# A 25th weight slot, in memory that intermediate buffers, routing weights and embedding tokens share

**Profiler page.** The page is one execution under the profiler, slowest core; times in us unless marked ns, Lnnn a source line. Parts: engine busy times, 40 slices in busy tenths (PEclk is TensorE's granted clock), DMA queues, the critical chain, the costliest instruction groups (busy, mean ns, idle before and its releaser), DMA issues.

```text
span 1072.7 us, 23735 instructions
## 1 busy us (share of the span) xinstructions
PE 1021.8 (95%) x10409; PEld 798.8 (74%) x10409; DVE 372.9 (35%) x877; ACT 336.4 (31%) x885; POOL 69.0 (6%) x97
## 2 busy tenths in 40 slices
PE   9999999999999999898676999999999999999998
PEld 6788888888888885353332688888888888877787
DVE  3465565565633144011000525513000110075551
ACT  3446456456446322011000231023111331233550
POOL 1112111111110000000000000000000000024000
PEclk9999999999999999999888999999999999999999
DMA  7222223233318988999999924433444344462221
GB/s 293 81 101 85 97 101 108 85 141 117 110 47 343 391 335 335 419 422 421 423 420 413 416 100 168 147 146 118 157 153 145 114 158 157 126 229 79 79 80 40
DMA packets 39036, 211.87 MB, mean 198 GB/s; under 512 B 4928, under 2 KB 10496, under 8 KB 16144
## 3 DMA queue, kind: packets, MB, share of 16 engines
q1 hardware_dynamic: 38928, 210.29, 50.8%
HBM read 209.16 MB, written 1.11 MB: 196 GB/s over the span
## 4 chain that ended last, share of the span: by engine, by line
PE 82%; SPq 12%; DMA 2%; ACT 1%; DVE 1%; issue 1%; POOL 0%; ACTq 0%; DVEq 0%; POOLq 0%
PE ps L2481 12%; PE ps L466 10%; SPq L241 10%; PE ps L469 5%; PE ps L2436 5%; PE ps L2320 5%; PE ps L2830 3%; PE ps L791 3%; PE ps L2895 3%; PE ps L2799 3%; PE ps L2145 3%; SPq L1504 2%; PE ps L487 2%; PE ps L508 2%; PE ps L1610 2%; PE ps L568 2%
## 5 line engine op out<-in xcount | busy, mean ns | idle before, releaser
L2481 PE MATMUL ps<-slots,yt 128*128 128x256 f32 x608 | 131.8, 379 | 0.0
L2481 PEld LDWEIGHTS ps<-slots,yt 128*128 128x128 f32 x608 | 115.4, 190 | 15.6
L466 PE MATMUL ps<-xt,slots 128*128 128x256 f32 x512 | 125.0, 388 | 0.0
L466 PEld LDWEIGHTS ps<-xt,slots 128*128 128x128 f32 x512 | 93.9, 192 | 12.4 <-issue 0.4
L469 PE MATMUL ps<-slots,xt 128*128 128x256 f32 x256 | 62.2, 386 | 0.0
L3228 POOL TENSOR_TENSOR arena<-arena 128x512 f32<-128x512 f32 (+1 forms) x8 | 17.8, 2262 | 629.0 <-DVE arena L3111 629.0
L1124 DVE SCALAR_TENSOR_TENSOR arena<-arena 128x256 f32<-128x256 f32 x128 | 57.1, 500 | 0.1
L2436 PE MATMUL ps<-slots,yt 128*128 128x256 f32 x256 | 56.6, 380 | 0.2
L2436 PEld LDWEIGHTS ps<-slots,yt 128*128 128x128 f32 x256 | 48.1, 190 | 7.1 <-ACT yt L286 0.5
L1610 PE MATMUL ps<-arena 128*32 128x512 f32 x224 | 45.6, 627 | 6.2 <-DMA arena<-in_wu 4.7
L469 PEld LDWEIGHTS ps<-slots,xt 128*128 128x128 f32 x256 | 46.2, 190 | 5.7
(11 more groups left out here) (431 smaller groups left out, 1749.2 us busy)
## 6 DMA issues: line engine op xcount, KB each, us to landing
slots<-in_wu SPq DMA_DIRECT2D x107, 1024.0 KB, 5.0
arena<-in_wu SPq DMA_DIRECT2D x44, 1024.0 KB, 25.8
extra<-in_wu SPq DMA_DIRECT2D x12, 1024.0 KB, 22.3
yt<-in_wu SPq DMA_DIRECT2D x8, 1024.0 KB, 24.5
xt<-in_wu SPq DMA_DIRECT2D x4, 1024.0 KB, 26.5
arena<-in_wu SPq DMA_DIRECT2D x8, 512.0 KB, 7.8
extra<-in_wu SPq DMA_DIRECT2D x8, 512.0 KB, 17.5
extra<-delta_rows SPq DMA_DIRECT2D x7, 512.0 KB, 6.5
```

What stands on the lines that cost most here:

```text
L466: q = M.matmul(bank(n, T), self.slots[:, s, k, n * P:(n + 1) * P], self.xt[:, k, :], start=(k == 0), stop=(k == KT - 1))
L2481: q = M.matmul(self.bank(s, UC, t * UC), self.xe[:, k, t * P:(t + 1) * P], self.slots[:, s, k, :], start=(t == 0 and k == 0), stop=(k == K ...
```

**Starting point.**

- median of 3 runs: 1075.99 us
- the profiled execution's own time: 1074.04 us
- its span: 1072.7 us
- PE busy: 1021.8 us (95%)
- DVE busy: 372.9 us (35%)
- ACT busy: 336.4 us (31%)
- weights' queue (q1): 210.29 MB, 50.8% of 16 DMA engines
- mean granted TensorE clock: 0.987

**Computes.**

```python
def first_block(x, p, ...):
    h = _gdn_mixer(x, ...)
    x = _layernorm(DEEPNORM_ALPHA * x + h, ln_g[i, 0], ln_b[i, 0])
    # 4 groups x 8 experts of hidden width 256, the 2 best experts of the best group per token
    h = _hier_moe(x, moe_w_group[i], moe_b_group[i], moe_w_router[i], moe_b_router[i],
                  moe_w_gate[i], moe_w_up[i], moe_w_down[i])
    x = _layernorm(DEEPNORM_ALPHA * x + h, ln_g[i, 1], ln_b[i, 1])
    x = x + jax.nn.sigmoid(x @ pe_w_gate[i]) * (p[i].astype(x.dtype) @ pe_w_proj[i])
    return x
```

**Patch.** The ring gets a 25th slot (24), in the arena below slot 6. To make room there, og (the product down), sg and hm (gate and hidden), sb and sw (the placing matrices) and the routing weights wr come to share the memory of og, and the tokens pt that of the low half of xg. Since the high half of og now overwrites sb and sw, VectorE makes sb again in each step, after the scatter of the step before. The tokens are loaded behind the pooling unit, after the last hidden product. The ring's order is changed, and that of the fills ahead of the first step: slots 0 and 1 come ahead of slot 3.

```diff
@@ -29,17 +29,17 @@
 BRANCH_STEP = 1
 OUT_SLOTS = ((0, 1, 3, 2), (0, 1, 3, 2))
 OUT_BANKS = (0, 1, 3, 4)
-RING = (15, 14, 13, 12, 11, 10, 4, 5, 9, 8, 7, 6, 16, 17, 0, 1, 2, 3, 18, 19, 20, 21, 22, 23)
+RING = (15, 14, 13, 12, 11, 10, 4, 5, 9, 8, 7, 6, 16, 17, 0, 1, 2, 20, 21, 19, 22, 23, 3, 18, 24)
 SEL = 64
 BUCKETS, MAXDIST = 32, 128
 ALPHA = 2.0 ** 0.25
 BIG = 1e30
 LEVELS = (1, 2, 4, 8, 16)
-NSLOT = 24
+NSLOT = 25
 SCRATCH = 1024
 GATE_SLOTS = (15, 14, 13, 12)
 TAKEN = -2.0 ** 126
-ARENA = 27500
+ARENA = 27716
 
 
 U_GDN = 0
@@ -220,9 +220,9 @@
             return self.yt[:, (s - 16) * 8:(s - 15) * 8, :]
         if s == 19:
             return self.xt[:, :, :]
-        if s > 19:
+        if 19 < s < 24:
             return self.extra[:, s - 20]
-        at = 0 if s == 18 else ARENA - (16 - s) * KT * UC
+        at = 0 if s == 18 else ARENA - (16 - s if s < 24 else 11) * KT * UC
         return self.arena[:, at:at + KT * UC].rearrange("p (a b) -> p a b", a=KT)
 
     def beside(self, s, n):
@@ -433,8 +433,8 @@
         self.fill(3, U_GOUT + 5)
         self.fill(2, U_GOUT + 7)
         self.fill(RING[12], U_MOE + 12)
-        for s in range(20, 24):
-            self.fill(s, U_MOE + s)
+        for u in (17, 18, 20, 21):
+            self.fill(RING[u], U_MOE + u)
 
     def gdn_tensor(self, g):
         M, c, bank, ps = self.nc.tensor, self.c, self.bank, self.ps
@@ -1369,7 +1369,7 @@
         self.top = 0
         NG, FT = GROUPS + EXPERTS, HID // P
         g.rows = al("rows", [P, 2, D])
-        g.wr, g.br = al("w_route", [P, KT, NG]), al("b_route", [P, NG])
+        g.br = al("b_route", [P, NG])
         g.stats, g.nm = al("stats", [P, NT, 26]), al("nm", [P, NT])
         g.lg = al("lg", [P, NT, NG])
         g.comb, g.sel = (al(n, [P, NT, GROUPS, EPG]) for n in ("comb", "sel"))
@@ -1377,14 +1377,16 @@
         g.e1, g.e2, g.o1, g.o2 = (al(n, [P, NT, EPG]) for n in ("e1", "e2", "o1", "o2"))
         g.best, g.top = (al(n, [P, NT, EPG]) for n in ("best", "top"))
         g.place, g.rest = al("place", [P, NT, EXPERTS]), al("rest", [P, NT, EXPERTS])
-        g.sb, g.sw = (al(n, [P, NT, GRP, CAP]) for n in ("sb", "sw"))
+        g.cr, g.lnf = al("cr", [P, NT, 1]), al("lnf", [P, 2, 2, KT])
+        self.enorm = al("enorm", [P, KT])
         g.xg = al("xg", [P, KT, P])
-        g.sg, g.hm = (al(n, [P, HID]) for n in ("sg", "hm"))
         g.ht, g.swt = al("ht", [P, FT, P]), al("swt", [P, NT, P])
-        g.og, g.cr = al("og", [P, D]), al("cr", [P, NT, 1])
-        g.pt, g.lnf = al("pt", [P, 2, T]), al("lnf", [P, 2, 2, KT])
-        self.enorm = al("enorm", [P, KT])
-        assert self.top <= ARENA - 10 * KT * UC
+        g.og = al("og", [P, D])
+        placed = g.og[:, 2 * HID:].rearrange("p (z t e s) -> p z t e s", z=2, t=NT, e=GRP)
+        g.sg, g.hm, g.sb, g.sw = g.og[:, 0:HID], g.og[:, HID:2 * HID], placed[:, 0], placed[:, 1]
+        g.wr = g.og[:, 2 * HID:2 * HID + KT * NG].rearrange("p (k n) -> p k n", k=KT)
+        g.pt = g.xg[:, 0:4].rearrange("p k s -> p (k s)").rearrange("p (f t) -> p f t", f=2)
+        assert self.top <= ARENA - 11 * KT * UC
         spilled = self.flat(9)[:, 0:2 * NT * HID].rearrange("p (z t n) -> p z t n", z=2, t=NT)
         g.sd, g.hd = spilled[:, 0], spilled[:, 1]
         g.hdt = g.og[:, 0:FT * T].rearrange("p (f t) -> p f t", f=FT)
@@ -1395,7 +1397,7 @@
         g.shift = g.hm[:, 0:NT * NG].rearrange("p (t n) -> p t n", t=NT)
         g.raw_units = ((0, 0, 4, 6, 1), (0, 4, 4, 7, 2), (1, 0, 4, 6, 3), (1, 4, 2, 7, 4), (1, 6, 2, 3, 5))
         g.half = lambda b: self.bank(b).rearrange("p (k s) -> p k s", k=KT // 2)
-        g.loaded, g.route_in = new("SP", "moe_inputs_in", 16), new("SP", "route_inputs_in", 16)
+        g.loaded, g.route_in, g.pt_in = (new("SP", n, 16) for n in ("moe_inputs_in", "route_inputs_in", "tokens_in"))
         (g.turned, g.raw_turned, g.folded, g.spread, g.routed, g.counted, g.spill_max, g.gathered_a, g.gathered, g.sw_turned,
          g.h_turned, g.downed, g.scattered) = (
             new("PE", n) for n in ("x_turned_in_banks", "raw_x_turned", "route_sums", "norm_rows_spread", "routed", "counted", "spill_max",
@@ -1469,13 +1471,9 @@
         SP.dma_start(g.wr[:, :, :], I["w_route"]).then_inc(*g.route_in.up())
         SP.dma_start(g.br[:, :], I["b_route"].to_broadcast([P, GROUPS + EXPERTS])).then_inc(*g.route_in.up())
         SP.dma_start(g.lnf, I["lnf"]).then_inc(*g.route_in.up())
-        SP.dma_start(g.pt[:, :, :], I["pt"]).then_inc(*g.loaded.up())
         SP.dma_start(self.enorm[:, :], I["feat"][:, F_ENORM:F_ENORM + KT]).then_inc(*self.enorm_in.up())
-        self.fill(RING[18], U_MOE + 18)
-        self.fill(RING[11], U_MOE + 11)
-        for u in (17, 14, 15, 16):
+        for u in (23, 24, 11, 14, 15, 22, 16, 13):
             self.fill(RING[u], U_MOE + u)
-        self.fill(RING[13], U_MOE + 13)
         SP.wait_ge(*g.routed(2))
         self.fill(RING[19], U_MOE + 19)
         for rows in (slice(0, KT // 2), slice(KT // 2, KT)):
@@ -1510,6 +1508,8 @@
         for at, name in ((0, "ln_g"), (1, "ln_b")):
             SP.dma_start(g.rows[:, at], I[name][0, 1:2].to_broadcast([P, D])).then_inc(*g.loaded.up())
         self.fill(5, U_POOL)
+        SP.wait_ge(*g.sw_turned(STEPS))
+        SP.dma_start(g.pt[:, :, :], I["pt"]).then_inc(*g.pt_in.up())
 
     def moe_tensor(self, g):
         M, bank, c = self.nc.tensor, self.bank, self.c
@@ -1807,7 +1807,7 @@
             x = x.rearrange("p (a n) -> p a n", a=2)
             w, b = self.ps[:, 4:6], self.ps[:, 6:8]
         else:
-            V.wait_ge(*g.loaded(3))
+            V.wait_ge(*g.loaded(2))
             V.wait_ge(*g.turned(2 * t + 2))
         V.tensor_tensor(x, x, w, ALU.mult).then_inc(*g.step.up())
         V.wait_ge(*g.step.last())
@@ -1939,7 +1939,10 @@
         V, bank = self.nc.vector, self.bank
         V.wait_ge(*g.sb_made(i + 1))
         if i > 0:
-            V.wait_ge(*g.sw_turned(i))
+            V.wait_ge(*g.scattered(i))
+            V.tensor_tensor(g.sb[:, :, :, :], self.c["places"].unsqueeze(1).unsqueeze(1).to_broadcast([P, NT, GRP, CAP]),
+                            self.by_rows(g.place, i), ALU.is_equal).then_inc(*g.step.up())
+            V.wait_ge(*g.step.last())
         V.tensor_tensor(g.sw[:, :, :, :], g.sb[:, :, :, :], self.by_rows(g.combv, i),
                         ALU.mult).then_inc(*g.sw_made.up())
         if i + 1 < STEPS:
@@ -2041,7 +2044,7 @@
 
 
         self.last_down(g)
-        self.nc.tensor.wait_ge(*g.loaded(1))
+        self.nc.tensor.wait_ge(*g.pt_in(1))
         self.nc.tensor.wait_ge(*self.arrived[4](self.multiplied[4].n + 1))
         self.embed_p(g, 2)
 
```

**Forecast.** DMA was taken as the limit from about 415 us until after the last expert weights, with the late tokens then delaying PE. 1076.0 + 10.9 (tokens) + 1.5 (clock) - 0.5 (later waits) = 1087.9 us, range 1084.5 to 1090.5.

**Effect.** The kernel now needs 1.4% more time.

| | before | after |
|---|---|---|
| median | 1075.18 us (6 runs) | 1090.61 us (6 runs, 1086.66 to 1092.61) |
| profiled execution | 1074.04 us, span 1072.7 us | 1089.81 us, span 1088.5 us |
| mean granted clock | 0.987 | 0.981 |

The ratio is 1.0139, 95% interval [1.0126, 1.0153]. The forecast was 1087.9 us, range 1084.5 to 1090.5. The direction was right and the time 2.7 us short, 0.1 us above the top of the range. As a change it was 11.9 us forecast (from 1076.0 us) against 15.4 us measured (from 1075.18 us).

The account below looks back on a forecast made before the run.

Parts of the forecast that it names:

- The wait on the tokens: Before the token product: tokens, issued last, land at 611.6 us against PE's start at 600.72 us, +10.9 us.
- The 25th slot's gain: Expert weight stream: one more unit loaded by PE's first expert products, last expert weights land about 2.5 us sooner.
- The clock: At the token product: PE, idle while waiting for the tokens, loses granted clock, costing about 1.5 us.
- Taken up in later waits: Behind the token wait: some of the added time may be absorbed by later waits, about 0.5 us.
- The rebuilt sb and the new waits behind the scatter: Expert steps: under 2 us of VectorE work, hidden beneath half a hidden product or a weight wait, nothing on path.
- The strongest rival: Token transfer skips the queue, lands before PE asks; the 2.5 us gain remains, 1073.5 us; chance of faster 0.05.

**Why the prediction was right in direction and 3 us short.**

The changed kernel is slower because the transfer of the embedding's tokens, 0.25 MiB that were loaded long ahead, is now issued last: behind the embedding's five weight units, two norm rows and the pool unit, 7 MiB in all. TensorE (PE) sits idle for 13.41 us until they land, and runs the next products at a lowered clock. With the tokens issued ahead of those 7 MiB and nothing else changed the kernel took 1075.27 us instead of 1090.61 us, as much as before the change (ratio 1.0005 [0.9992, 1.0019]). In the old kernel, with 24 slots and no shared memory, the late tokens alone brought 1093.68 us; in its profiled execution their part was 15.66 us, and the rest was there before the experts' first products.

- **The wait on the tokens: right in kind, 2.3 us too small.** The forecast took the landing of the second norm row in the old kernel (611.0 us), added the pool unit and the tokens, and took off 2.5 us for a stream that the 25th slot puts ahead: 611.6 us, or 10.9 us of delay. The tokens landed at 614.0 us. The adding up holds: with 2 MiB fewer ahead of them they landed 5.04 us earlier. The step that failed is the 2.5 us taken off. The second norm row landed at 610.9 us in the changed kernel, 0.1 us earlier, and the last scatter, PE's last work ahead of the tokens' product, ended only 0.25 us earlier (600.63 against 600.88 us). So PE idled 13.41 us, a delay of 13.16 us.
- **The 25th slot's gain: 2.5 us forecast, 0.25 us seen.** A unit fewer behind the experts' first products was to bring 2.5 us. From the issue of the ring's second round to the first product with the last weights it took 186.2 us before (409.96 to 596.18) and 184.4 us after (411.52 to 595.93), 1.8 us less. But the second round was issued 1.6 us later in the profiled execution. About 1.0 us of that was there when the norm's small table lnf was issued (372.22 against 371.21 us), and 0.6 us is that table, which took 13.86 us to land and 13.29 us before. Both differ from execution to execution: with the tokens last in the old kernel the second round was issued at 415.88 us. With the tokens put ahead and all else of the change kept, the one profiled execution has the gate products 0.89 us earlier than the old kernel (606.05 against 606.94 us), but the median of ten runs shows no gain. Why the rest of the 2.5 us is missing, and whether the change makes such late starts more frequent (1071.85 to 1078.46 us in those ten runs, 1074.17 to 1075.89 us in thirteen of the old kernel), stays open.
- **The clock: right in kind, 1.1 us too small.** A loss of 1.5 us was forecast from an old stretch with a granted clock of 0.66. The token product's 16 records took 6.06 us, at a granted clock of 0.50 from 610 to 615 us and 0.62 in the 5 us behind, where they had taken 3.45 us: 2.61 us. With PE kept busy by 29 products of constants through the wait they took 3.72 us at a clock of 1.00. The Trainium skill, "TensorE: Matmul & The Clock Gate", section "What's actually happening", says that a gate lets only a part of the pulses through to an array that has been idle, down to 1.2 GHz of 2.4; the 0.50 of this trace agrees.
- **Taken up in later waits: wrong.** 0.5 us was forecast. The gate products start 15.77 us later and the span is 15.8 us longer, so nothing was taken up; PE has no wait from the tokens' product to the first gate products.
- **The rebuilt sb and the new waits behind the scatter: as forecast, not seen on the path.** Making sb again takes VectorE 0.43 us a step, and no wait of PE in the experts' stage ends on it. With the tokens put ahead all of it is still there, and the kernel takes 1075.27 us. That time holds the slot's gain too, so a price of up to about the size of that gain can't be excluded from the time alone.
- **The strongest rival, a small transfer that lands ahead of the megabytes in front of it: refuted.** The tokens took 21.8 us to land, more than the 0.5 MiB norm rows issued just ahead (17.2 and 19.9 us), and the three landed in the order of issue, at 607.7, 610.9 and 614.0 us. The Trainium skill, "DMA: Bandwidth & Descriptors", section "Queues, rings and completion order", says that each DMA engine takes up the descriptors of one ring in their order, and that completion is all the same not first in, first out; these three landings agree with the first and show no case of the second.

The sum as measured up to the gate products: 13.41 us idle and 2.61 us of clock, less the 0.25 us that the stage was ahead, is 15.77 us. The forecast had 10.9 + 1.5 - 0.5 = 11.9 us.

**What to carry to other kernels.**

When a buffer is moved into shared memory, ask first what becomes of its transfer: it can't start before the memory is free, and by then it may join a full queue. Its cost is then not its own size but the bytes ahead of it, here 21.8 us from issue to landing for 0.25 MiB. The remedy here was the place in the order of issue: right behind the last expert weights, which PE needs earlier, and ahead of what it needs later, the same transfer cost nothing on the path and the kernel got 15.3 us back. A lead that a stream is expected to gain has to be checked at its start as well: the stream was 1.8 us shorter, but started 1.6 us later. And a wait of TensorE can be paid twice: 13.41 us of idling, then 2.61 us of clock.

**What the runs showed of the hardware.**

- Behind an idle PE the next products ran slow, and not in proportion to the idle time: 8.39 us of idling cost the 16 records 3.03 us (6.48 against 3.45), 13.41 us cost 2.61 us, 13.39 us cost 2.28 us (5.73). In one execution 2.29 us of idling ahead of 388.00 us was followed by a granted clock of 0.60 and 0.55 and a loss of 3.35 us, while 1.19 us of it in the changed kernel at the same place lost none (2.00 and 3.50 us for the two groups behind it). These are single executions, and no run varied the length of this short wait by itself.
- A lost clock can cost more than the wait before it: there 2.29 us of waiting was followed by 3.35 us of loss.
- On one queue that is full the landing time of a small transfer follows the bytes ahead of it: 2 MiB fewer moved it by 5.04 us, 2.5 us for each MiB. From the first product with the last expert weights (595.93 us) to the landing of the tokens, 7.25 MiB further on, it took 18.1 us, an estimate of 2.5 us for each again.
